# A hybrid decoder layer: instruction emission ordered by simulated finish times instead of by rounds

**Trace summary.** The page is one execution under the profiler, slowest core; times in us unless marked ns, Lnnn a source line. Parts: engine busy times, 40 slices in busy tenths (PEclk is TensorE's granted clock), DMA queues, the critical chain, the costliest instruction groups (busy, mean ns, idle before and its releaser), DMA issues.

```text
span 1966.0 us, 26518 instructions; the slowest of 8 cores (1959.7 to 1966.0 us)
## 1 busy us (share of the span) xinstructions
PE 1227.5 (62%) x7359; PEld 801.0 (41%) x7456; DVE 855.4 (44%) x1566; ACT 1046.3 (53%) x1906; POOL 842.4 (43%) x1740
## 2 busy tenths in 40 slices
PE   0026577675847676675857667584766667486675
PEld 0014444444535343443534444353544444353442
DVE  1111634445353534536353444535354453635354
ACT  1325655555475555556565555546455555655543
POOL 0003644444534544444544444453444445444442
PEclk9997777787867878786877777687787778677777
DMA  7941001010020202001020201002020100102010
GB/s 249 312 142 53 12 1 65 1 52 14 1 65 1 65 1 65 1 14 52 1 65 1 65 1 41 25 1 65 1 65 1 57 9 11 55 1 65 1 44 22
DMA packets 19316, 86.52 MB, mean 44 GB/s; under 512 B 2001, under 2 KB 2018, under 8 KB 18146
## 3 DMA queue, kind: packets, MB, share of 16 engines
q1 hardware_dynamic: 19170, 84.81, 13.4%
HBM read 68.03 MB, written 16.78 MB: 43 GB/s over the span
## 4 chain that ended last, share of the span: by engine, by line
PE 45%; ACT 22%; issue 12%; DVE 10%; DMA 5%; POOL 5%; DVEq 0%; ACTq 0%; POOLq 0%; another core or an unknown queue 0%; SPq 0%
PE pb L54 43%; ACT L54 6%; ACT lm L54 4%; DMA stg<-w_in 3%; ACT SG L54 2%; PE ptb L54 2%; POOL lu L54 2%; ACT HT L54 2%; DVE YT L54 1%; ACT la L54 1%; POOL LT L54 1%; DVE lh L54 1%; DMA stg<-w_out 1%; DVE KD L54 1%; DVE S L54 1%
## 5 line engine op out<-in xcount | busy, mean ns | idle before, releaser
L54 PE MATMUL pb<-HT,W 128*128 128x256 bf16 (+1 forms) x3712 | 560.6, 317 | 39.8 <-ACT HT L54 22.2
L54 PEld LDWEIGHTS pb<-HT,W 128*128 128x128 bf16 (+1 forms) x3712 | 418.0, 114 | 165.0 <-issue 53.0
L54 POOL TENSOR_TENSOR lu<-lu,LT 128x256 f32<-128x256 f32 x384 | 282.8, 736 | 57.9 <-POOL LT L54 1.3
L54 ACT ACT_TABLE_LOAD x162 | 207.8, 1283 | 56.5 <-PE pb L54 36.7
L54 DVE SCALAR_TENSOR_TENSOR SG<-SG,pb 128x512 bf16<-128x512 bf16 x128 | 87.7, 685 | 329.8 <-ACT SG L54 329.8
L54 PE MATMUL pb<-W,YT 128*128 128x512 bf16 x993 | 226.1, 386 | 5.0 <-POOL YT L54 3.4
L54 POOL TENSOR_SCALAR LT<-lu,PV 128x256 f32<-128x256 f32 x384 | 197.9, 515 | 44.3 <-POOL lu L54 44.3
L54 ACT ACTIVATE hb<-xl 128x1024 bf16<-128x1024 f32 x64 | 67.2, 1051 | 224.7 <-DVE xl L54 215.4
L54 DVE SCALAR_TENSOR_TENSOR liu<-lti,lu 128x256 bf16<-128x256 f32 x128 | 71.8, 561 | 244.7 <-ACT lti L54 232.8
L54 POOL COPY lu<-UH 128x3 f32<-128x3 f32 x128 | 23.9, 186 | 324.9 <-ACT lu L54 324.8
L54 PEld LDWEIGHTS pb<-W,YT 128*128 128x128 bf16 x1024 | 101.6, 99 | 126.2 <-issue 15.6
(11 more groups left out here) (106 smaller groups left out, 2079.2 us busy)
## 6 DMA issues: line engine op xcount, KB each, us to landing
xl<-x SPq DMA_DIRECT2D x64, 512.0 KB, 6.5
stg<-w_in SPq DMA_DIRECT2D x8, 2312.0 KB, 10.5
out<-xl SPq DMA_DIRECT2D x32, 512.0 KB, 2.8
stg<-w_out SPq DMA_DIRECT2D x4, 2048.0 KB, 10.1
stg<-w_mem_kv SPq DMA_DIRECT2D x2, 2048.0 KB, 10.0
MX<-mem SPq DMA_DIRECT2D x2, 512.0 KB, 7.2
FGB<-fgb SPq DMA_DIRECT2D x1, 512.0 KB, 6.6
stg<-wa SPq DMA_DIRECT2D x1, 512.0 KB, 7.0
```

Of the source, the lines that this page charges most:

```text
L54: return lambda e: getattr(e, name)(*a, **k)
```

**Old kernel.**

- time, median of 2 runs: 1966.81 us (1966.56 to 1967.06)
- the profiled execution: 1967.51 us, span of its slowest core 1966.0 us
- cores: 1959.7 to 1966.0 us, granted clock 0.775 to 0.778
- PE busy: 1227.5 us, 62%
- PEld busy: 801.0 us, 41%
- ACT busy: 1046.3 us, 53%
- DVE busy: 855.4 us, 44%
- POOL busy: 842.4 us, 43%
- chain that ended last: PE 45%, ACT 22%, issue 12%, DVE 10%, DMA 5%, POOL 5%

**Reference program.**

```python
D_MODEL, BATCH, SEQ, MEM_LEN = 1024, 8, 4096, 256
h = rms_norm(x, norm_g)
u_lru, q_gla, k_gla, v_gla, g_lr, q_xa, gate = split(h @ w_in)   # 1024,256,256,512,16,512,2048
u = causal_depthwise_conv(u_lru, conv_w, conv_b)                 # width 4
y_lru = rg_lru(u, w_a, b_a, w_i, b_i, lam)   # 8 heads of 128: two sigmoid gates,
                                             # h_t = a_t h_{t-1} + sqrt(1-a_t^2) (i_t u_t)
y_gla = gla(q_gla, k_gla, v_gla, g_lr, ...)  # 4 heads, chunks of 64, state 64 x 128, RMSNorm per head
y_xa = memory_cross_attention(q_xa, rms_norm(mem), w_mem_kv)     # 4 heads, 256 memory tokens
y = concatenate([y_lru, y_gla, y_xa]) * silu(gate)
x = x + y @ w_out
return rms_norm(x, final_norm_g)
```

**Change tried.** Each emitted instruction gets an estimated duration, and `Sched` keeps a simulated time for each engine and an end for each semaphore token. `interleave` calls the generator whose last chunk ended earliest in that simulation. A generator that emits nothing (one that is blocked, or an empty `yield`) is set to the lowest time of the others plus 0.05. `rounds` becomes a budget of calls: 5 rounds are 5 x 7 = 35 calls, empty ones among them. The prefetch stream waits for `out_ok` instead of for six calls.

```diff
+def _est_us(eng, name, k):
+    try:
+        if eng == "pe":
+            n = _free_elems(k["identity"] if name == "transpose" else k["rhs"])
+            if name != "transpose" and k["rhs"].dtype == F32:
+                n *= 4
+            return 0.03 + n / 1200.0
+        n = _free_elems(k["out"]) if "out" in k else _free_elems(k["ap"])
+        if eng == "act":
+            return 0.2 + n / 1200.0
+        if eng == "dve":
+            f = 6.5 if name == "reciprocal" else 2.0 if name == "tensor_tensor_scan" else 1.0
+            return 0.1 + f * n / 960.0
+        if eng == "pool":
+            return 0.3 + n / 450.0
...
     def op(self, eng, fn, reads=(), writes=()):
...
-        self._deps(eng, reads, writes)
+        ready = self._deps(eng, reads, writes)
...
+        end = max(self.eng_t[eng], ready) + _est_us(eng, name, k)
+        self.eng_t[eng] = end
+        self.tok_t[tok] = end
+        self.last_end = max(self.last_end, end)
...
     def dma(self, eng, fn, dkey, reads=(), writes=()):
...
+        start = max(self.eng_t[eng], ready)
+        self.eng_t[eng] = start + 0.1
+        self.tok_t[tok] = start + 3.0
+        self.last_end = max(self.last_end, start + 3.0)
...
         def gen_prefetch(tt):
-            for _ in range(6):
+            while not out_ok[0]:
                 yield
...
         def interleave(gens, rounds=None):
-            while gens and (rounds is None or rounds > 0):
-                if rounds is not None:
-                    rounds -= 1
-                for gw in list(gens):
-                    g, w = gw
-                    for _ in range(w):
-                        try:
-                            next(g)
-                        except StopIteration:
-                            gens.remove(gw)
-                            break
+            for gw in gens:
+                if len(gw) < 3:
+                    gw.append(0.0)
+            budget = None if rounds is None else rounds * sum(gw[1] for gw in gens)
+            spins = 0
+            while gens and (budget is None or budget > 0):
+                gw = min(gens, key=lambda q: q[2])
+                tot = sum(sch.cnt.values()) + sum(sch.dcnt.values())
+                sch.last_end = 0.0
+                try:
+                    next(gw[0])
+                except StopIteration:
+                    gens.remove(gw)
+                    continue
+                if budget is not None:
+                    budget -= 1
+                if sum(sch.cnt.values()) + sum(sch.dcnt.values()) == tot:
+                    spins += 1
...
+                    others = [q[2] for q in gens if q is not gw]
+                    gw[2] = (min(others) if others else gw[2]) + 0.05
+                else:
+                    spins = 0
+                    gw[2] = sch.last_end
```

More of the change, by code:

```diff
@@ L53, in _bind, with _free_elems @@
     name, a, k = r.call
-    return lambda e: getattr(e, name)(*a, **k)
+    return (lambda e: getattr(e, name)(*a, **k)), name, k
+def _free_elems(ap):
+    n = 1
+    for d in list(ap.shape)[1:]:
+        n *= int(d)
+    return n
+def _est_us(eng, name, k):
[13 more added lines that the diff above has]
+            return 0.3 + n / 450.0
+    except Exception:
+        pass
+    return 0.3
 class Sched:
@@ L63, in __init__ @@
         self.dcnt = {}
+        self.eng_t = {e: 0.0 for e in ENGS}
+        self.tok_t = {}
+        self.last_end = 0.0
     def _wait(self, eng, dep):
@@ L74, in _deps @@
     def _deps(self, eng, reads, writes):
+        ready = 0.0
         for b in reads:
@@ L77, in _deps @@
                 self._wait(eng, b.w)
+                ready = max(ready, self.tok_t.get(b.w, 0.0) + (0.0 if b.w[0] == eng else 0.35))
         for b in writes:
@@ L80, in _deps @@
                 self._wait(eng, b.w)
+                ready = max(ready, self.tok_t.get(b.w, 0.0) + (0.0 if b.w[0] == eng else 0.35))
             for k, v in b.r.items():
                 self._wait(eng, (k, v))
+                ready = max(ready, self.tok_t.get((k, v), 0.0) + (0.0 if k == eng else 0.35))
+        return ready
     def _mark(self, tok, reads, writes):
@@ L93, in op @@
         reads = [b for b in reads if not b.excl]
-        self._deps(eng, reads, writes)
+        ready = self._deps(eng, reads, writes)
         self.cnt[eng] += 1
         tok = (eng, self.cnt[eng])
-        self.cmds[eng].append(("op", _bind(fn), eng, 1))
+        f, name, k = _bind(fn)
+        self.cmds[eng].append(("op", f, eng, 1))
+        end = max(self.eng_t[eng], ready) + _est_us(eng, name, k)
+        self.eng_t[eng] = end
+        self.tok_t[tok] = end
+        self.last_end = max(self.last_end, end)
         self._mark(tok, reads, writes)
     def dma(self, eng, fn, dkey, reads=(), writes=()):
-        self._deps(eng, reads, writes)
+        ready = self._deps(eng, reads, writes)
         self.dcnt[dkey] = self.dcnt.get(dkey, 0) + 16
         tok = (dkey, self.dcnt[dkey])
-        self.cmds[eng].append(("op", _bind(fn), dkey, 16))
+        f, name, k = _bind(fn)
+        self.cmds[eng].append(("op", f, dkey, 16))
+        start = max(self.eng_t[eng], ready)
+        self.eng_t[eng] = start + 0.1
+        self.tok_t[tok] = start + 3.0
+        self.last_end = max(self.last_end, start + 3.0)
         self._mark(tok, reads, writes)
@@ L625, in interleave @@
         def interleave(gens, rounds=None):
-            while gens and (rounds is None or rounds > 0):
-                if rounds is not None:
-                    rounds -= 1
-                for gw in list(gens):
-                    g, w = gw
-                    for _ in range(w):
-                        try:
-                            next(g)
-                        except StopIteration:
-                            gens.remove(gw)
-                            break
+            for gw in gens:
[16 more added lines that the diff above has]
+                    spins += 1
+                    if budget is None:
+                        assert spins < 200000, "emission scheduler stuck"
+                    others = [q[2] for q in gens if q is not gw]
[3 more added lines that the diff above has]
+                    gw[2] = sch.last_end
         for j in range(NSUB):
```

**After the run.** Run time went up by 21.3%.

The changed kernel takes 2387.57 us, against 1966.9 us for the kernel before in the same comparison: a ratio of 1.213, 95% interval 1.2119 to 1.2146, or some 420 us more. The forecast was 2020 us, between 1890 and 2110. The profiled execution has a span of 2381.8 us on its slowest core.

What follows compares the result with a forecast made beforehand. No single full engine; in the late part ScalarE and its in-order chains set the pace. Net +2 to +7 us a tile, with load idle time and spacing about +3.5 over 15 tiles, +53: 2020 us, between 1890 and 2110.

Steps and rivals of the forecast that it cites:

- Five GLA and seven LRU chunks move behind the projection: Emission around the output projection: ahead of it 4 GLA chunks (before: 9) and 3 LRU (before: 10), the rest behind.
- 20 to 25 forecast: Part of a tile ahead of the output projection: loses PE and ScalarE work and shortens by 20 to 25 us.
- 22 us of moved ScalarE work, at 80% busy, lengthen the late part by 27 us: Behind the projection: some 33 moved activations and four table loads, estimated 22 us, lengthen that part by 27 us.
- 79% and 87% in two windows of 10 us: Late part of a tile, kernel before: ScalarE's busy shares, read as ScalarE and its in-order chains setting the pace.
- Better spacing of dependent chunks gives back most of the load's 8 us: Behind the projection: prefetch's Square idles ScalarE some 8 us a tile; spacing attention scores and LRU chunks returns most.
- +3.5 us a tile: Whole tile: all terms together, about +3.5 us over 15 tiles, +53 us in the kernel.
- +2 to +7: Whole tile: net of the longer late part and shorter early part, in us, before load idle time and spacing.
- The strongest way to the other side: Early part dense matmuls at full clock, late part ScalarE above 90%: 6 us less a tile, 1875 us; no separate chance.

**Why the prediction was wrong.**

**The main cause.** The new order did not change the work. It added 405 us of idle time to TensorE, in a kernel in which TensorE and ScalarE take their instructions in the order of emission and wait for one another. The change falls into two halves, and each was measured without the other. With only the part ahead of the output projection changed (12 chunks less), the kernel took 186 us more than the kernel before; with only the order behind the projection changed, 192 us more; with both, 420 us. What the trace shows at each idle place is the same: the head of TensorE's queue waits for something that stands far back in another engine's queue. There are two such places.

- Behind the projection, the x load stands at the head of ScalarE's queue. ScalarE idles some 8 us until it has landed, and TensorE 15.0 us, since its next matmul needs a logarithm that ScalarE has behind the load. With the load held back in the changed kernel until six gate chunks are out, 145 us came back; put first in the kernel before, with nothing else changed, it cost 187 us. This cause is shown in both directions.
- At the tile's end LRU is alone, for 12 chunks; in the kernel before it never is. TensorE's waits for GpSimd's convolution and for the copied transposes rose by 169 and 69 us. This is read from the trace, and its price is not isolated. With GpSimd's operations left out of the end by which the streams are ordered, 150 us came back, but the waits at the tile's end fell by only 36 us.

The Trainium skill states in "TensorE: Matmul & The Clock Gate", section "Architectural detail: the array is 16× 32×32, not 1× 128×128", that the queues of ScalarE and VectorE are strict FIFOs, and that TensorE's can pull weight loads ahead of matmuls in flight. The trace agrees: in the 15.0 us in front of the GLA matmul no matmul of the gate chunk behind it ran, though it waited for nothing.

**"Five GLA and seven LRU chunks move behind the projection": right.** Emitted ahead of it are 14 chunks, those that the prediction counted. The part up to the projection's end shrank by 27 us (62.3 to 35.3), against 20 to 25 forecast.

**"22 us of moved ScalarE work, at 80% busy, lengthen the late part by 27 us": the step that failed.** The moved ScalarE time was right in kind (35.1 to 51.2 us, so 16 us instead of 22), but the late part grew by 53.6 us. ScalarE's busy share there did not hold; it fell from 69% (35.1 of 50.9 us) to 49% (51.2 of 104.5). The prediction read 79% and 87% in two windows of 10 us as if ScalarE were the late part's limit, and then divided work by that share. A share holds only as long as there is other work to put between the steps of a chain. At the old share the late part would be 74 us; the other 30 us are waits.

**"Better spacing of dependent chunks gives back most of the load's 8 us": wrong, and the size too.** The 8 us of ScalarE were exact (8.4 us on average in each of 14 tiles). But the price is paid by TensorE, whose head waits for what is behind the load: 15.0 us here, and 22.0 instead of 6.0 us in the old order with the prefetch first. Spacing did shorten one wait, that for the attention scores (104.9 to 7.1 us over the span), but that for GLA's logarithm rose by 261. The sum itself took +3.5 us a tile, less than its own terms give: the middle of +2 to +7 is 4.5, and something of the 8 us was to stay.

**What the prediction did not see: LRU alone at the end.** It followed the new rule through the early calls and did not follow it to the tile's end. There the rule gives LRU one turn to each turn of the others, where the rounds gave it two, and holds it back further as long as GpSimd's simulated chain runs (0.87 us for an operation of 256 columns, where the trace has means of 491 and 746 ns). Twelve LRU chunks are then left with no other stream.

**The strongest way to the other side** was half right: the early part did become a dense run of matmuls at a granted clock of 1.00 (two windows of 10 us with 10.00 us busy). The other half, ScalarE above 90% busy behind it, was 49%.

**What stays open.** How the 192 us of the order behind the projection divide between the load and LRU's end. The run that measured them also had 30 table loads more than the kernel before or the changed one (38.5 us of ScalarE), whose share was not tested. With the prefetch held back in that same order the kernel was not faster but 2.6% slower (1.123 instead of 1.097 of the kernel before): the load still stood ahead of GLA's Square, where TensorE idled 10.5 instead of 14.8 us, and the simulated times, and with them the order of the other streams, had changed. Which of these moves cost the 2.6% was not separated. LRU is alone at the end, for seven chunks, even when only the part ahead of the projection is changed, so its end is a part of those 186 us too. No run had only LRU's share of turns changed.

**What to carry to other kernels.**

Before timing a new order of emission, write out the whole order of one steady period, not its first part, and look for two things: an operation that waits for a load or another engine right behind a long stage that keeps that engine idle, and a stream with a long chain that is left alone at the end. A stream's priority might better come from how much chain it has left than from when its last piece ended; no run here tested that. And do not price moved work by the busy share of the part where it lands: here the part behind the projection got 16 us more of ScalarE work and, with the waits that came with the new order, grew by 54.

**What the runs showed of the hardware.**

Nothing new of single instructions: table loads took 1283 ns in all eight kernels, and ScalarE's Square of a block of x 1.04 to 1.07 us. What was not expected is how one wait grows from engine to engine: a load that made ScalarE idle for 8.2 us raised an idle time of TensorE from 6.0 to 22.0 us, and the calls of one stream, each two rounds earlier, cost 9.5% of the kernel's time.
